# Three seven-product pairs per gate/up chunk instead of two, with part of the gain moved from the weights to the turned input

### What does this kernel compute?

```python
def swiglu_ffn(x, norm_pre, w_gate, w_up, w_down, norm_post):
    h = rms_norm(x, norm_pre)
    a = jax.nn.silu(jnp.einsum('bsd,df->bsf', h, w_gate)) * jnp.einsum('bsd,df->bsf', h, w_up)
    y = jnp.einsum('bsf,fd->bsd', a, w_down)
    return x + rms_norm(y, norm_post)
```

### What does the change do?

Chunks 2 to 9 now have three pairs, at the heads of quads 1, 2 and 3; chunk 1 keeps two, moved to quads 2 and 3. Since a pair adds units of different tiles, its weights must be free of the gain: tiles 4 to 7 of the turned input are put together from their halves, scaled and split again while the input is opened, and tiles 0 to 3 in chunk 1 (two at a time, as soon as TensorE has read them for that chunk), so that from then on only chunk 1's quad 0 still scales weights. The rows' sums for pairs have three entries instead of two. VectorE's four sums of a pair are cut in three steps, and between them stand the closing of the chunk before (quad 1), the turning of its hidden tile (quad 2, before: ahead of the last split of quad 1) and its low half (quad 3). `add_parts` and the copy of the first bank move from the middle of quad 3 to its end, and wait for a mark of the product that fills the bank. SyncE issues its transfers in the same order as before:

```diff
-FAST_QUADS = (1, 2)
 TILE_ORDER = (0, 2, 3, 1)
 FAST_CHUNKS = range(1, FFC - 1)
+RESCALED = ((4, 4), (0, 2), (2, 2))
+
+
+def fast_quads(i):
+
+    if i not in FAST_CHUNKS:
+        return ()
+    return (2, 3) if i == FAST_CHUNKS[0] else (1, 2, 3)
+
+
 FAST_DOWN = (range(4, 10), range(2, 10))
 DOWN_PAIRS = 8
 SUM_BATCHES = ((2, 4), (4, 6), (6, 8), (0, 2))
-GATE_SUMS = len(FAST_QUADS) * len(FAST_CHUNKS)
+GATE_SUMS = sum(len(fast_quads(i)) for i in FAST_CHUNKS)
...
-            xs_hi = mrow("xs_hi", [P, 2, BANK], F32R)
-            xs_lo = mrow("xs_lo", [P, 2, BANK], F32R)
-            mrow("between", [P, 2, BANK])
+            xs_hi = mrow("xs_hi", [P, 3, BANK], F32R)
+            xs_lo = mrow("xs_lo", [P, 3, BANK], F32R)
...
+            def scale_hi(layer, n, gain):
+
+                act.wait_ge(x_joined, len(RESCALED) * layer + n + 1)
+                k0, ks = RESCALED[n]
+                for k in range(ks):
+                    g = gain + k0 + k
+                    last = nc.scalar.activation(xT_hi[:, k0 + k, :], joined(n)[:, k, :], ACT.Copy, scale=vecs[:, g:g + 1])
+                last.then_inc(x_scaled_hi, 1)
...
-                def keep_first(n, z, dst, kept):
-
-                    act.wait_ge(sums_used, n)
+                def keep_first(filled, z, dst):
+
+                    act.wait_ge(shared_filled, filled)
...
                 for i in range(1, FFC):
-                    split_quad(i * 4 + q0, gain, 0)
+                    q = i * 4 + q0
+                    split_quad(q, *(gain, 0) if i == 1 else ())
                     silu(i - 1, 0)
                     silu(i - 1, 1)
                     for c in range(1, 4):
-                        if i in FAST_CHUNKS and c in FAST_QUADS:
-                            split_fast(i * 4 + q0 + c, gate_sum(layer, i, c), gate_raw_sum)
-                        elif i in FAST_CHUNKS:
-                            split(i * 4 + q0 + c, 0, gain + 4)
-                            split(i * 4 + q0 + c, 1, gain + 5)
-                            keep_first(gate_sum(layer, i, FAST_QUADS[-1]), par if i % 2 == 0 else 1 - par, parts, i)
-                            split(i * 4 + q0 + c, 2, gain + 6)
-                            split(i * 4 + q0 + c, 3, gain + 7)
+                        if c in fast_quads(i):
+                            split_fast(q + c, gate_sum(layer, i, c), gate_raw_sum, i == 1 and c == 2)
                         else:
-                            split_quad(i * 4 + q0 + c, *(gain, 4) if c == 3 else ())
+                            for s in range(4):
+                                split(q + c, s)
+                                if i == 1 and c == 1 and s == 2:
+                                    scale_hi(layer, 1, gain)
                         if c == 2:
                             hi_hid(i - 1, 0)
                             hi_hid(i - 1, 1)
+                    if i in FAST_CHUNKS:
+                        keep_first(2 * closing(layer, i - 1) + 1, par if i % 2 == 0 else 1 - par, parts)
...
+            def join_x(layer, n, q, s):
+
+                dve.wait_ge(units_used, used_count(q, s))
+                if n == 2:
+                    dve.wait_ge(x_scaled, len(RESCALED) * layer + n)
+                k0, ks = RESCALED[n]
+                nc.vector.tensor_tensor(joined(n), xT_hi[:, k0:k0 + ks, :], xT_lo[:, k0:k0 + ks, :], ALU.add).then_inc(x_joined, 1)
+
+            def scale_lo(layer, n, gain):
+
+                dve.wait_ge(x_joined, len(RESCALED) * layer + n + 1)
+                dve.wait_ge(x_scaled_hi, len(RESCALED) * layer + n + 1)
+                k0, ks = RESCALED[n]
+                for k in range(ks):
+                    g = gain + k0 + k
+                    last = nc.vector.scalar_tensor_tensor(xT_lo[:, k0 + k, :], joined(n)[:, k, :], vecs[:, g:g + 1],
+                                                          xT_hi[:, k0 + k, :], ALU.mult, ALU.subtract)
+                last.then_inc(x_scaled, 1)
...
                 dve.wait_ge(xT_lo_ready, parted(b, 1, 3))
+                dve.wait_ge(x_scaled, len(RESCALED) * (e // 2) + 1)
                 dve.wait_ge(y_gained, 8 * e + 8)
-                join_rows(gate_raw_sum, first_tiles(xT_hi, 8, 2), first_tiles(xT_lo, 8, 2), 2)
-                sum_rows(gate_raw_sum, 2, (1 + len(SUM_BATCHES)) * (e // 2) + 1)
+                join_rows(gate_raw_sum, first_tiles(xT_hi, 4, 3), first_tiles(xT_lo, 4, 3), 3)
+                sum_rows(gate_raw_sum, 3, (1 + len(SUM_BATCHES)) * (e // 2) + 1)
...
+                def begin_sums(q, n, raw_sum):
 
                     if n > 1:
                         dve.wait_ge(sum_lo_ready, n - 1)
                     for s in range(2):
                         dve.wait_ge(raw_landed[s], landings(q, s) * 16)
-                    b11, b12, b21, b22 = [raw[:, s, h * BANK:(h + 1) * BANK] for s in range(2) for h in range(2)]
-                    t3, t2, t4 = [raw_sum[:, n * BANK:(n + 1) * BANK] for n in range(3)]
-                    after(nc.vector.tensor_tensor(t3, b12, b22, ALU.add))
+                    b11, b12, b21, b22 = pair_halves(q)
+                    sum_step[q] = step(nc.vector.tensor_tensor(raw_sum[:, 0:BANK], b12, b22, ALU.add))
+
+                def sum_corner(q, raw_sum):
+
+                    b11, b12, b21, b22 = pair_halves(q)
+                    dve.wait_ge(dve_step, sum_step[q])
                     nc.vector.tensor_tensor(b12, b11, b12, ALU.add).then_inc(raw_corner_ready, 1)
-                    after(nc.vector.tensor_tensor(t2, t3, b11, ALU.add))
-                    nc.vector.tensor_tensor(t4, t2, b21, ALU.add).then_inc(raw_sum_ready, 1)
+                    sum_step[q] = step(nc.vector.tensor_tensor(raw_sum[:, BANK:2 * BANK], raw_sum[:, 0:BANK], b11, ALU.add))
+
+                def end_sums(q, raw_sum):
+
+                    b11, b12, b21, b22 = pair_halves(q)
+                    dve.wait_ge(dve_step, sum_step[q])
+                    nc.vector.tensor_tensor(raw_sum[:, 2 * BANK:3 * BANK], raw_sum[:, BANK:2 * BANK], b21, ALU.add).then_inc(
+                        raw_sum_ready, 1)
...
                     for s in range(3):
-                        split(q, s, gain + s)
+                        split(q, s, gain + s if i == 1 else None)
                     if i - 1 in FAST_CHUNKS:
                         for t in range(T):
                             wait_sum(dve, t, gu0_ready, i + 11 * layer, q - 1)
                             close(kept, 1 - z, parts, t, 0)
-                    split(q, 3, gain + 3)
+                    split(q, 3, gain + 3 if i == 1 else None)
                     if i - 1 not in FAST_CHUNKS:
                         dve.wait_ge(x_rs_ready, 2 * (e - 1) + 4)
                         hidden(i - 1, 0)
                         hidden(i - 1, 1)
-                        lo_rows(rows + 1, xs_lo[:], gate_raw_sum[:, 0:2 * BANK].rearrange("p (a c) -> p a c", c=BANK), xs_hi[:])
+                        lo_rows(rows + 1, xs_lo[:], gate_raw_sum.rearrange("p (a c) -> p a c", c=BANK), xs_hi[:])
                     if 1 in fast:
-                        dve.wait_ge(rows_lo_ready, rows + 1)
-                        sum_units(q + 1, gate_sum(layer, i, 1), gate_raw_sum)
-                    if i - 1 in FAST_CHUNKS:
+                        begin_sums(q + 1, gate_sum(layer, i, 1), gate_raw_sum)
+                        close(kept, 1 - z, parts, 0, 1)
+                        sum_corner(q + 1, gate_raw_sum)
+                        close(kept, 1 - z, parts, 1, 1)
+                        end_sums(q + 1, gate_raw_sum)
+                    elif i - 1 in FAST_CHUNKS:
                         for t in range(T):
                             close(kept, 1 - z, parts, t, 1)
                     split(q + 1, 0)
                     split(q + 1, 1)
                     if 1 in fast:
                         lo_sums(gate_sum(layer, i, 1), gate_raw_sum, gate_sum_lo[:])
+                    if i == 1:
+                        join_x(layer, 1, q, 1)
                     if i - 1 in FAST_CHUNKS:
                         dve.wait_ge(closed, closed_count(layer, i - 1))
                         hidden(i - 1, 0)
                         hidden(i - 1, 1)
                     split(q + 1, 2)
-                    turn_hidden(i - 1, 0)
-                    turn_hidden(i - 1, 1)
+                    if i == 1:
+                        scale_lo(layer, 1, gain)
                     split(q + 1, 3)
+                    if i == 1:
+                        join_x(layer, 2, q, 3)
+                        dve.wait_ge(rows_lo_ready, rows + 1)
                     if 2 in fast:
-                        sum_units(q + 2, gate_sum(layer, i, 2), gate_raw_sum)
+                        begin_sums(q + 2, gate_sum(layer, i, 2), gate_raw_sum)
+                        turn_hidden(i - 1, 0)
+                        sum_corner(q + 2, gate_raw_sum)
+                        turn_hidden(i - 1, 1)
+                        end_sums(q + 2, gate_raw_sum)
+                    else:
```

(106 more changed lines are left out.)

2 lines of the change are left out of this document (1 added, 1 removed).

### Where does the old version spend its time?

The page is one execution under the profiler, slowest core; times in us unless marked ns, Lnnn a source line. Parts: engine busy times, 40 slices in busy tenths (PEclk is TensorE's granted clock), DMA queues, the critical chain, the costliest instruction groups (busy, mean ns, idle before and its releaser), DMA issues.

```text
span 1962.1 us, 26334 instructions
## 1 busy us (share of the span) xinstructions
PE 1945.9 (99%) x9646; PEld 1653.3 (84%) x9646; DVE 1570.1 (80%) x2016; ACT 1114.0 (57%) x1396; POOL 201.8 (10%) x127
## 2 busy tenths in 40 slices
PE   9999999999999999999999999999999999999998
PEld 7898888888888888888899988788888888888886
DVE  5755478888888868788699996688888888688787
ACT  6544465555555545555778875465555555455454
POOL 1000000000000000000489950000000000000000
PEclk9999999999999999999999999999999999999999
DMA  9645557666766766666355545557666667766564
GB/s 330 235 144 190 182 172 236 214 229 218 241 225 223 239 222 209 211 193 207 138 193 178 184 143 194 164 195 248 225 218 212 222 228 243 241 203 214 191 213 154
DMA packets 138011, 408.13 MB, mean 208 GB/s; under 512 B 15330, under 2 KB 38498, under 8 KB 137378
## 3 DMA queue, kind: packets, MB, share of 16 engines
q1 hardware_dynamic: 135796, 396.84, 61.7%
q0 software_dynamic: 2096, 9.70, 1.3%
HBM read 392.84 MB, written 13.63 MB: 207 GB/s over the span
## 4 chain that ended last, share of the span: by engine, by line
PE 97%; DVE 1%; ACT 1%; issue 0%; DMA 0%; POOL 0%; SPq 0%; DVEq 0%; ACTq 0%; POOLq 0%
PE acc L1705 68%; PE acc L1896 5%; PE acc L1897 5%; PE acc L1895 5%; PE acc L1716 4%; PE acc L1718 4%; PE acc L1717 4%; DMA raw<-in_units 0%; PE acc L2057 0%; PE acc L1757 0%; DVE x L1136 0%; PE acc L1755 0%; PE acc L2035 0%; ACT junk L698 0%; DVE acc L1119 0%
## 5 line engine op out<-in xcount | busy, mean ns | idle before, releaser
L681 ACT ACTIVATE w_hi<-raw 128x1024 fp32r<-128x1024 f32 x480 | 502.3, 1058 | 488.9 <-PE acc L1705 276.8
L1100 DVE TENSOR_TENSOR w_lo<-raw,w_hi 128x1024 fp32r<-128x1024 f32 x412 | 493.8, 1219 | 147.8 <-ACT w_hi L681 146.2
L1102 DVE SCALAR_TENSOR_TENSOR w_lo<-raw,vecs,w_hi 128x1024 fp32r<-128x1024 f32 x222 | 282.6, 1282 | 161.6 <-ACT w_hi L681 161.0
L681 ACT ACTIVATE w_hi<-raw,vecs 128x1024 fp32r<-128x1024 f32 x222 | 254.7, 1152 | 250.8 <-PE acc L1705 175.2
L1705 PE MATMUL acc<-w_hi,xT_hi 128*128 128x512 f32 x1240 | 383.4, 390 | 2.3 <-DVE w_lo L1102 1.7
L1705 PE MATMUL acc<-w_lo,xT_hi 128*128 128x512 f32 x1240 | 382.0, 389 | 0.0
L1705 PE MATMUL acc<-w_hi,xT_lo 128*128 128x512 f32 x1240 | 381.8, 389 | 0.0
L1705 PEld LDWEIGHTS acc<-w_hi,xT_hi 128*128 128x128 f32 x1240 | 231.7, 188 | 52.4 <-issue 3.5
L1705 PEld LDWEIGHTS acc<-w_lo,xT_hi 128*128 128x128 f32 x1240 | 232.7, 188 | 48.6
L1705 PEld LDWEIGHTS acc<-w_hi,xT_lo 128*128 128x128 f32 x1240 | 232.7, 188 | 48.5
L1716 PE MATMUL acc<-xT_hi,w_hi 128*128 128x256 f32 x640 | 181.2, 283 | 0.0
(11 more groups left out here) (276 smaller groups left out, 2697.9 us busy)
## 6 DMA issues: line engine op xcount, KB each, us to landing
raw<-in_units SPq DMA_DIRECT2D x702, 512.0 KB, 4.2
hid_turned_blocks<-tok SPq DMA_DIRECT2D x44, 256.0 KB, 4.1
tok<-hid_turned_blocks SPq DMA_DIRECT2D x176, 64.0 KB, 2.1
gpost<-in_post POOLq DMA_DIRECT2D x4, 1024.0 KB, 8.0
x<-in_x POOLq DMA_DIRECT2D x4, 512.0 KB, 8.2
c_raw<-in_consts POOLq DMA_DIRECT2D x4, 512.0 KB, 7.3
out<-x SPq DMA_DIRECT2D x8, 256.0 KB, 2.8
xT_raw<-in_xT SPq DMA_DIRECT2D x3, 512.0 KB, 7.2
```

Source lines behind the costliest of these rows:

```text
L681: nc.scalar.activation(w_hi[:, s, :], raw[:, s, :], ACT.Copy, scale=scale).then_inc(hi_ready, 1)
L1100: ins = nc.vector.tensor_tensor(w_lo[:, s, :], raw[:, s, :], w_hi[:, s, :], ALU.subtract)
L1102: ins = nc.vector.scalar_tensor_tensor(w_lo[:, s, :], raw[:, s, :], vecs[:, gain:gain + 1], w_hi[:, s, :], ALU.mult, ALU.subtract)
```

### How long did it take before?

| what | value |
| --- | --- |
| time, median of 3 (lowest to highest) | 1963.16 us (1962.33 to 1963.37) |
| span of the profiled execution | 1962.1 us |
| TensorE busy | 1945.9 us, 99% |
| VectorE busy | 1570.1 us, 80% |
| ScalarE busy | 1114.0 us, 57% |
| chain that ended last | PE 97%, DVE 1%, ACT 1% |
| granted TensorE clock | 9 or more tenths of full speed in all 40 slices |
| a unit's low half with the gain, without it (VectorE) | 1282 ns, 1219 ns |
| a unit's load, issue to landing, median | 4.2 us |
| store of half a hidden tile, its fetch by quarters, median | 4.1 us, 2.1 us |

### What did the forecast say?

TensorE sets the chunks' time until VectorE's waits for quad 3's loads stall it: 22 us of stalls less 5.4 saved, +17 per layer, +34 in all on 1963.2, less misjudged overlap; predicted 1994 us, range 1958 to 2016.

### Faster or slower?

Change in run time: +2.0%.

The changed kernel takes 2002.17 us (median; 2000.18 to 2002.63) against 1963.16 us before: 1.0196 of the time before, 95% interval 1.0184 to 1.0209. It is slower by 39 us.

A forecast was written before the change was run, and what follows sets the result against it.

The forecast's parts named there:

- the late issue: SyncE's queue, gate/up chunks: quad 3's loads wait behind the hidden tile's store to fetch (4.1 us) and eight fetches (3.65 us).
- The saving: TensorE, chunks 2 to 9 of each layer: sixteen pairs save three matmuls each, 16 x 0.67 = 10.8 us.
- VectorE's room: VectorE, per chunk: 5.2 us idle, less 3.7 of added work and 0.7 of chunk shrinkage, leaves 0.8 us.
- The hold of the loads: Before quad 3's sums: 4.1 + 1.8 + 5.1 = 11 us from the second turn, against about 7 us of VectorE work.
- The moved turn: Hidden tile's turn, split round quad 2's sums: its second half ends about 4.4 us later against VectorE's own order.
- a main wait: VectorE before quad 3's sums, which wait for both units: idle some 4 us each chunk.
- The lead: VectorE's lead of some 4 us covers the first wait, leaving 8 x 3.3 - 4 = 22 us of stalls per layer.
- a smaller loss a chunk: Forecast loss in chunks 2 to 9: about 44.4 us of VectorE against 41.1 of TensorE, 3.3 us of stall each.

### Why was the prediction right, and which of its steps were off?

The prediction was 1994 us (1958 to 2016), slower. Measured were 2002.17 us against 1963.16 us before, 1.0196 of the time before.

**The main cause.** The third pair makes VectorE read the first two units of quad 3 ahead of its sums, and their loads stand in SyncE's queue behind the hidden tile's trip to DRAM and back. VectorE waits there for some 3.3 us a chunk, and as it has little idle time left, TensorE waits too. Two runs show it. Without the trip, and with the same work on VectorE, the kernel took 1956.3 us, 46 us less, and TensorE was busy throughout. With the trip kept and only the third pair left out it took 1967.0 us. It takes both. Of the 3.3 us in the chunk looked at, 2.4 us are the late issue of the second load (540.14 us, its slot free at 537.7). The rest is that a slot comes free only 4.0 us of VectorE's work ahead of the sums, while the load takes 4.8 us to land. With the eight fetches left out that load went out as soon as its slot was free, and VectorE still waited 1.4 and 2.4 us in two chunks; without the whole trip it waited 0.8 and 0.4 us. The prediction named the late issue alone.

**The saving was right.** One product of three matmuls less in each of sixteen chunks was put at 10.8 us, from 0.225 us a matmul. Without the trip a chunk took 41.5 us instead of 42.2, 0.7 us less as forecast; both lengths are 0.4 us above the forecast's 41.1 and 41.8, as a matmul takes 0.227 us. The whole of that run gained 0.47%, 9 us.

**VectorE's room was right in kind, and a little wider than told.** The prediction had 40.4 us of work in a chunk of 41.1. The trace has 39.4 us of it (a chunk of 43.8 us less 4.4 idle), and without the trip that work fitted: VectorE was 95% busy and TensorE had no gap in the first layer's chunks.

**The hold of the loads was right, with sizes that in part cancelled.** From the second turn's end to the start of quad 3's sums 11 us were forecast and 10.0 measured (534.99 to 545.02), against about 7 us of VectorE's work. The forecast took the store's landing as 4.1 us, as the profile before had it; in the changed kernel, where it is issued later, it takes 2.1 us. Against that, the forecast let half of the eight fetches (1.8 us) stand behind the second turn, and all eight did (3.8 us). So the first load went out 4.7 us after the second turn's end, where 5.9 were forecast, and the wait became 3.3 us instead of 4. That so close a number came out is in part luck.

**The moved turn was not the cause it was made.** The prediction laid the wait to the second turn, which the change ends 4.4 us later. By its own sum the turn in its old place would leave no wait (11 us of trip against 7 + 4.4 us of work). But with the turns put back ahead of quad 1's last split the kernel still took 1994.1 us: VectorE waited 2.5 and 3.5 us in two chunks, as the store lands after 4.1 us again, and in the first of them 12.4 us passed from the second turn's end to the sums, against 10.0 us of work. The weak step was to carry a landing time from one place in the queue to another. The moved turn is worth 8 us of the 39.

**Two small waits were missing, and one of them was made by the clock.** VectorE also waits 1.1 us before quad 1's sums (their loads go out when quad 0's first two units are split, and only two splits and two closings lie between). So a usual chunk has 4.4 us of idle time and 39.4 of work, 43.8 us, where 4 and 40.4, 44.4 us, were forecast: one wait too few stands against work and a main wait that were put too high. In five of the sixteen chunks VectorE waits another 1.1 us for the product that fills a bank. Each of the five follows a stretch in which TensorE's granted clock fell, some 5 us of the 39 in all by these waits, and the prediction had no such term.

**The lead was not there, and a smaller loss a chunk made up for it.** About 4 us by which VectorE runs ahead of TensorE were to cover the first of the eight chunks. They did not: TensorE's stop in it was the longest of all, 3.4 us, and the distance 44.8 us. Chunk 1 has its second pair in quad 3 as well, so VectorE already waited 3.2 us there and TensorE stopped for 0.7 us; that this used up the lead is argued, not shown. Against that, a chunk cost 2.0 us more than before (44.1 for 42.2), where 2.6 were forecast (44.4 for 41.8). Over the eight chunks the two cancel, 16.8 us measured and 17 forecast, and that is luck. With 3.8 us lost up to their start, 1.3 of them before chunk 1, and 1.1 given back behind them, the layer came to 19.5 us.

**What the trip's parts cost.** The fetches, with the time to issue them, are the larger part. The kernel with a quarter of the fetched bytes and the same eight issues took 1993.0 us, that without fetches 1972.2, that without the trip 1956.3. The Trainium skill ("DMA: Bandwidth & Descriptors", Issuing engines are not separate DMA queues) calls the time that a sequencer takes to issue a DMA usually small relative to the DMA itself. For one fetch of 64 KB the trace agrees, with about 0.47 us of issue against 2.9 us to landing; but the eight are issued one behind the other, and what stands behind them in the queue waits for all, 3.77 us. The same page of the Trainium skill ("DMA: Bandwidth & Descriptors", Rules for kernel authors) advises to put many small transfers together, as under 64 KB they are mostly overhead. These have just 64 KB, and with a quarter of the bytes, 16 KB, their issue took 3.69 us, hardly less.

**Still open.** The time of issue is not the whole of it: with quad 3's first two loads issued ahead of the fetches the kernel took 2005.5 us, as the sums' wait fell by 10.9 us in the first layer's chunks and the hidden tile's rose by 10.7. How the transfers in flight share the queue was not taken apart, and neither fewer issues for the same bytes nor another engine's queue was tried.

### What carries over to other kernels?

Before an engine is made to read a buffer earlier, look at what stands ahead of that buffer's load in the issuing queue, not only at how long a load takes: here a load that takes 4.8 us to land was issued 2.4 us after its slot was free, and its reader waited 3.3 us. Look also at how much work the reader has between the moment the slot is freed and the moment it needs the new contents: with 4.0 us of work against 4.8 us or more to landing, some wait stayed even without the hold. An engine that is 86% busy behind the limiting one has room for its own added work, but none for a new wait; count both against the same idle time. And a measured landing time holds only for the place in the queue where it was measured.

### What did the runs show of the hardware?

A 256 KB store took 4.1 us (median) when it was issued 0.6 us behind a weights' load and 2.1 us when it was issued 2.4 us behind one (the first in the kernel with the turns put back, the second in the changed kernel), with nothing else of the store changed.

TensorE's clock fell behind some of the new stops. Four windows of the kernel after (columns as above):

```profile
530.00:540.00 10.00, 10.00 (x46) 8.29 (x45) 10.00 (x12) 4.98 (x5) 0.00 (x0) 1.00 0.62 208
540.00:550.00 10.00, 8.04 (x36) 6.36 (x35) 6.74 (x10) 4.63 (x6) 0.00 (x0) 1.00 0.61 221
550.00:560.00 10.00, 10.00 (x37) 8.10 (x38) 8.85 (x10) 5.36 (x7) 0.00 (x0) 0.83 0.65 211
560.00:570.00 10.00, 10.00 (x46) 8.29 (x45) 8.92 (x12) 5.30 (x7) 0.00 (x0) 1.00 0.64 210
```

After 2.0 us without work at 548 to 550 the granted clock has a mean of 0.83 in the next 10 us, that is a third of them at the lower of its two levels (1.2 GHz) and the rest at the upper (2.4 GHz), and TensorE starts 37 matmuls instead of 46. The changed kernel's chunks have five such windows, while there is none in the chunks of the kernel before, nor in those of the kernels without the third pair, without the fetches and without the trip. Each of the five is followed by a wait of VectorE of 1.0 to 1.1 us ahead of `add_parts` (here the one at 556.01), and the changed kernel's other chunks have no such wait. So the clock adds about 1.1 us to a chunk whose order VectorE sets, less than the nine matmuls missing would take (2.0 us at 0.227 us). Not every stop is followed by the lower clock: stops of 1.96 and 2.31 us in the first layer were, and those of 3.37, 2.51 and 2.43 us were not; what makes the difference is open.
